# Final gate's modulation row: summed on GpSimd between heads instead of on VectorE before the gate branch

## The diff under test

The gate row of layer 1 is no longer among the rows that VectorE sums (24 tiles of `ada_w` instead of 32 there). Its eight tiles are read into a buffer of their own (`ada3`) one at a time, and GpSimd multiplies each with its column of `silu(c)` and adds it up in `acc3`, two or three tiles after each of the first three heads. TensorE sums `acc3` over the partitions within the output projection, by a matrix of ones, so that all partitions hold the row; VectorE adds the bias, which is read broadcast into `g1_bc`. The row's way through DRAM and the `g1` matmuls between the gate branch's jobs go. In SyncE's order the gate branch's tiles stand ahead of the reloaded tokens, and ScalarE's copies follow that order.

```diff
-        ada_later = [(l, part, k) for l, part in ((0, 2), (1, 0), (1, 1), (1, 2)) for k in range(KB)]
+        ada_later = [(l, part, k) for l, part in ((0, 2), (1, 0), (1, 1)) for k in range(KB)]
...
+        END_GATE = ((0, 1), (2, 3, 4), (5, 6, 7))
...
# SyncE
-            more_to(22)
+            more_to(20)
             load_to(TI[("zb", 0)])
-            more_to(26)
-            load_to(TI[("zb", 1)])
-            more_to(4 * KB)
-            sp.wait_ge(more_used, 4 * KB)
-            sp.dma_start(b1_row[:], ada_b1.unsqueeze(0)).then_inc(c_b1, 16)
-
-            RA.wait(sp, ("v", KV_ORDER[3], 2))
+            more_to(3 * KB)
+            load_to(TI[("zb", 3)])
             load_xh(0)
-            load_to(TI[("zb", 2)])
             load_xh(1)
-            load_to(TI[("zb", 3)])
+            load_to(TI[("zb", 5)])
             sp.wait_ge(k_conv, 2 * HEADS)
             sp.dma_start(ccs[:], ccs_in).then_inc(ada_landed[2], 16)
             load_fw(0)
             load_fw(1)
+            load_to(TI[("zb", 7)])
             load_xh(2)
             load_xh(3)
-            load_to(TI[("zb", 5)])
+            load_to(TI[("wa", 0)])
             load_xh(4)
             load_xh(5)
-            sp.wait_ge(g1_ready, 1)
-            sp.dma_start(g1_dram[:].unsqueeze(0), g1_row[:]).then_inc(g1_spilled, 16)
             load_to(TI[("wa", 1)])
...
+            def load_end_gate(n):
+
+                if n:
+                    sp.wait_ge(g1_used, n)
+                sp.dma_start(ada3[:], ada_w[1, n * P:(n + 1) * P, 2 * D:3 * D]).then_inc(g1_landed, 16)
+
             for h in range(HEADS):
 
+                if h:
+                    load_to(TI[("o", 2 * h + 1)])
+                    load_end_gate(END_GATE[h - 1][1])
+                    load_to(TI[("za", 2 * h + 1)])
+                    for n in END_GATE[h - 1][2:]:
+                        load_end_gate(n)
                 load_to(TI[("za", 2 * h + 1)] + RING)
...
+                if h == 0:
+                    RA.wait(sp, ("yb", GROUPS - 1))
+                if h + 1 < HEADS:
+                    load_end_gate(END_GATE[h][0])
             sp.wait_ge(pv_done, NCH * HEADS)
             sp.dma_start(xw[:], xw_in).then_inc(c_xw, 16)
+            sp.dma_start(g1_bc[:], ada_b1.partition_broadcast(P)).then_inc(c_g1, 16)
...
# GpSimd
+            def end_gate(n):
+
+                col = c_silu[:, 0, n:n + 1]
+                pool.wait_ge(g1_landed, 16 * (n + 1))
+                if n == 0:
+                    ins = pool.tensor_scalar(acc3[:], ada3[:], col, None, ALU.mult)
+                else:
+                    pool.tensor_scalar(ada3[:], ada3[:], col, None, ALU.mult)
+                    pool.drain()
+                    ins = pool.tensor_tensor(acc3[:], acc3[:], ada3[:], ALU.add)
+                ins.then_inc(g1_used, 1)
+                end = pool.drain()
+                if n == KB - 1:
+                    end.then_inc(g1_ready, 1)
...
                 if h + 1 < HEADS:
+                    end_gate(END_GATE[h][0])
+                    low_to(("o", 2 * h + 3))
+                    end_gate(END_GATE[h][1])
                     low_to(("za", 2 * h + 3))
+                    for n in END_GATE[h][2:]:
+                        end_gate(n)
...
# TensorE
             gate_b(0)
             mod2(2)
-            pair = RA.take(pe, ("g1",))
-            pe.wait_ge(acc_done, 4)
-            for half in range(2):
-                ins = pe.matmul(pair[:, half, :], ones[:], acc[1][:, half * 512:half * 512 + 512], start=True, stop=True)
-            ins.then_inc(RA.done, 1)
...
                 half_product(m, half)
-
+                if (m, half) == (WO_AHEAD - 1, 0):
+
+                    pe.wait_ge(g1_ready, 1)
+                    for c in range(2):
+                        ins = pe.matmul(ps[3][:, c, :], ones[:], acc3[:, c * 512:c * 512 + 512], start=True, stop=True)
+                    ins.then_inc(g1_summed, 1)
+
+            pe.wait_ge(g1_read, 1)
...
# ScalarE
-            xh_high_of(0)
-            highs_to(TI[("zb", 2)])
-            xh_high_of(1)
             highs_to(TI[("zb", 3)])
             gate_b(0)
+            highs_to(TI[("zb", 5)])
+            xh_high_of(0)
+            xh_high_of(1)
+            gate_b(1)
+            highs_to(TI[("zb", 7)])
             xh_high_of(2)
             xh_high_of(3)
-            highs_to(TI[("zb", 5)])
-            gate_b(1)
+            gate_b(2)
             xh_high_of(4)
             xh_high_of(5)
-            highs_to(TI[("zb", 7)])
-            gate_b(2)
             highs_to(TI[("e",)])
             gate_b(3)
...
# VectorE
-            ada_more(16, 22)
+            ada_more(16, 20)
             conv(6)
             mod2(1)
-            ada_more(22, 26)
+            ada_more(20, 24)
             conv(7)
-            ada_more(26, 32)
...
-            xh_low_of(0)
-            xh_low_of(1)
             mod2(2)
             gains(2, SCALE1, 1)
-            pair = RA.wait(dve, ("g1",))
-            dve.wait_ge(c_b1, 16)
-            dve.tensor_tensor(g1_row[:], flat(pair)[0:1], b1_row[:], ALU.add).then_inc(RA.out(("g1",)), 1)
-            dve.drain().then_inc(g1_ready, 1)
-            for g in range(2, FG):
+            for g in range(FG):
                 xh_low_of(g)
...
+                if m == 0:
+                    dve.wait_ge(g1_summed, 1)
+                    dve.wait_ge(c_g1, 16)
+                    dve.tensor_tensor(g1_bc[:], g1_bc[:], flat(ps[3]), ALU.add)
+                    dve.drain().then_inc(g1_read, 1)
```

More of the change, by code:

```diff
@@ L267, in program @@
         wmask = r("wmask", [P, NQ])
-        b1_row = at("b1_row", [1, D], F32, W2)
-        g1_row = at("g1_row", [1, D], F32, W2)
         r = Region(KVB, KVA)
@@ L320, in program @@
         yf_lo = at("yf_lo", [P, KB, NW], F32R, Z_AT)
-        y_hi = at("y_hi", [P, KB, NW], F32R, W2)
+        r = Region(W2, END)
+        y_hi = r("y_hi", [P, KB, NW], F32R)
+        ada3 = r("ada3", [P, D])
+        acc3 = r("acc3", [P, D])
         r = Region(spare, spare_end)
@@ L363, in program @@
         v_dram = nc.dram_tensor("v_scratch", [2, P, NCH, DH], F32)
-        g1_dram = nc.dram_tensor("g1_scratch", [D], F32)
         jobs_s = []
@@ L388, in program @@
         jobs_a += [("rows",)]
-        jobs_a += [("zb", 0), ("mod2", 2), ("g1",)] + [("zb", i) for i in range(1, GROUPS)]
+        jobs_a += [("zb", 0), ("mod2", 2)] + [("zb", i) for i in range(1, GROUPS)]
         jobs_f = [("cf", 0), ("cf", 1), ("e",)]
@@ L506, in program @@
         acc_done = sem("acc_done")
-        c_b1, g1_ready, g1_spilled = sem("c_b1"), sem("g1_ready"), sem("g1_spilled")
+        g1_landed, g1_used, g1_ready, g1_summed, g1_read = [sem(n) for n in ("g1_landed", "g1_used", "g1_ready", "g1_summed", "g1_read")]
         xh_high, xh_low = sem("xh_high"), sem("xh_low")
@@ L716, in _ @@
             sp.dma_start(inv[:], inv_in.rearrange("g n -> (g n)").partition_broadcast(P)).then_inc(c_cm, 16)
-            sp.wait_ge(g1_spilled, 16)
-            sp.dma_start(g1_bc[:], g1_dram[:].partition_broadcast(P)).then_inc(c_g1, 16)
             for i in range(RING_LATE):
@@ L1451, in _ @@
                     if g == 0:
-                        act.wait_ge(g1_spilled, 16)
+                        act.wait_ge(more_used, 3 * KB)
+                        RA.wait(act, ("mod2", 2))
                     if g >= 2:
@@ L2137, in _ @@
             dve.wait_ge(c_last, 16)
-            dve.wait_ge(c_g1, 16)
             dve.drain()
```

## The computation

```python
for l in range(2):
    mod_x = jax.nn.silu(c) @ ada_w[l] + ada_b[l]             # (1024,) @ (1024, 3072)
    shift_x, scale_x, gate_x = jnp.split(mod_x[:, None, :], 3, axis=-1)
    hx = _rmsnorm(x, norm_g[l]) * (1 + scale_x) + shift_x
    # layer 0: q, k, v, o, z_a, u_b, z_b, gates = hx @ win
    #   y_a: 4 heads of mLSTM, gated by sigmoid(o) and silu(z_a)
    #   y_b = _fourier_mix(u_b, fw) * silu(z_b)
    #   y = concatenate([y_a, y_b]) @ wout
    # layer 1: pooling mixer, gate z, wout
    x = x + gate_x * y
return _rmsnorm(x, final_g)
```

## The kernel as it stood

| what | value |
|---|---|
| median of 2 runs | 838.14 us (838.12 to 838.16) |
| the profiled execution's own time | 836.37 us |
| its span, slowest core (6) | 834.7 us (cores: 826.6 to 834.7) |
| TensorE matmul busy | 786.9 us (94%) |
| VectorE busy | 475.9 us (57%) |
| ScalarE busy | 303.5 us (36%) |
| GpSimd busy | 242.2 us (29%) |
| chain that ended last: TensorE, VectorE, DMA | 51%, 17%, 13% |
| reads of `ada_w` tiles by `ada1` | 32, from 137.8 to 323.3 us |

### One profiled run, no edit

How to read it: one execution, slowest core, us unless ns; L and a number is a source line. 1 busy time by engine, 2 the same in 40 slices (tenths; PEclk the granted TensorE clock), 3 DMA queues, 4 the chain that set the end, 5 groups by cost and what they waited for, 6 DMA issues and landing times.

```text
span 834.7 us, 12984 instructions; the slowest of 8 cores (826.6 to 834.7 us)
## 1 busy us (share of the span) xinstructions
PE 786.9 (94%) x4692; PEld 685.3 (82%) x4692; DVE 475.9 (57%) x608; ACT 303.5 (36%) x473; POOL 242.2 (29%) x175
## 2 busy tenths in 40 slices
PE   4889999999989999699999999999999999999996
PEld 2558899898989899689988687797796899999882
DVE  2939524695575465417553677487487645399102
ACT  4724310322361112634345646356275144221001
POOL 0011110411244411430043745725527456200000
PEclk9989999999999899899999999999999999999998
DMA  8993337336843454833222025034030334899960
GB/s 249 338 309 121 126 101 228 101 127 168 222 129 126 148 180 129 285 144 127 89 78 100 2 75 202 2 101 177 2 125 27 99 126 127 264 336 327 341 241 26
DMA packets 35163, 129.86 MB, mean 156 GB/s; under 512 B 3842, under 2 KB 5514, under 8 KB 33948
## 3 DMA queue, kind: packets, MB, share of 16 engines
q1 hardware_dynamic: 34524, 123.78, 45.7%
q10 hardware_dynamic: 576, 5.24, 2.2%
HBM read 116.95 MB, written 12.06 MB: 155 GB/s over the span
## 4 chain that ended last, share of the span: by engine, by line
PE 51%; DVE 17%; DMA 13%; POOL 4%; DVEq 4%; issue 3%; ACT 3%; POOLq 2%; ACTq 1%; SPq 1%
PE ps L796 10%; PE ps L798 9%; PE ps L797 9%; DMA ada<-in_ada_w 5%; DMA w_raw<-in_tiles 4%; PE ps L1240 3%; PE ps L1099 3%; POOL w_lo L482 3%; DVE acc L1628 3%; PE ps L1210 3%; PE ps L896 2%; DMA v_scratch<-v_tok 2%; PE ps L1106 2%; PE ps L1223 2%; POOLq L774 2%
## 5 line engine op out<-in xcount | busy, mean ns | idle before, releaser
L482 POOL TENSOR_TENSOR w_lo<-w_raw,w_hi 128x1024 fp32r<-128x1024 f32 x65 | 161.0, 2484 | 414.8 <-ACT w_hi L1261 411.9
L1261 ACT ACTIVATE w_hi<-w_raw 128x1024 fp32r<-128x1024 f32 x74 | 76.4, 1054 | 65.1 <-DMA w_raw<-in_tiles 49.4
L796 PE MATMUL ps<-hw,w_hi 128*128 128x368 f32 (+1 forms) x256 | 89.5, 350 | 8.4 <-POOL w_lo L482 7.9
L796 PE MATMUL ps<-w_hi,h_hi 128*128 128x256 f32 (+1 forms) x320 | 91.6, 286 | 0.6 <-POOL w_lo L482 0.6
L798 PE MATMUL ps<-w_hi,h_lo 128*128 128x256 f32 (+1 forms) x320 | 91.0, 284 | 0.0
L797 PE MATMUL ps<-w_lo,h_hi 128*128 128x256 f32 (+1 forms) x320 | 90.9, 284 | 0.0
L797 PE MATMUL ps<-hw,w_hi 128*128 128x368 f32 (+1 forms) x256 | 86.3, 337 | 0.0
L798 PE MATMUL ps<-hw,w_lo 128*128 128x368 f32 (+1 forms) x256 | 86.2, 337 | 0.0
L1099 PE MATMUL ps<-p_buf,v_tok 128*128 128x368 f32 (+7 forms) x320 | 74.2, 377 | 3.1 <-DVEq L2027 2.7
L1099 PEld LDWEIGHTS ps<-p_buf,v_tok 128*128 128x128 f32 x320 | 53.6, 190 | 27.3 <-issue 9.3
L1628 DVE SCALAR_TENSOR_TENSOR acc<-ada,c_silu,acc 128x1024 f32<-128x1024 f32 x28 | 45.0, 1608 | 35.3 <-DMA ada<-in_ada_w 32.6
(11 more groups left out here) (270 smaller groups left out, 1594.3 us busy)
## 6 DMA issues: line engine op xcount, KB each, us to landing
w_raw<-in_tiles SPq DMA_DIRECT2D x74, 512.0 KB, 3.8
w_two<-in_tiles SPq DMA_DIRECT2D x28, 1024.0 KB, 19.3
ada<-in_ada_w SPq DMA_DIRECT2D x32, 512.0 KB, 4.5
ada_buf<-in_ada_w SPq DMA_DIRECT2D x16, 512.0 KB, 18.9
x_raw<-in_x_tok SPq DMA_DIRECT2D x8, 512.0 KB, 13.7
st_scratch<-st SPq DMA_DIRECT2D x16, 192.0 KB, 7.3
v_raw<-st_scratch SPq DMA_DIRECT2D x6, 512.0 KB, 6.2
xh_scratch<-xh_t SPq DMA_DIRECT2D x6, 512.0 KB, 3.5
```

The costliest lines, as they stand in the source:

```text
L482: return eng.tensor_tensor(w_lo[s][:], w_raw[s][:], w_hi[s][:].bitcast(F32), ALU.subtract)
L796: pe.matmul(dst, ah, bh, start=start, stop=False)
L1261: act.activation(w_hi[SLOT[n]][:], w_raw[SLOT[n]][:], ACT.Copy).then_inc(w_high, 1)
```

## Measured

The kernel now needs 1.1% more time.

The changed kernel took 846.03 us (median of 11 executions) where the kernel before took 838.45 us beside it (median of 10). The ratio is 1.0114, with a 95% interval of 1.0074 to 1.0155: slower by about 1.1%. One die was disturbed in some executions of both kernels; the ratio leaves these out.

A forecast was written before the change was run, and what follows sets the result against it. Where the change acts, TensorE was taken to bound the kernel, except for one hole. The terms 8.6 - 0.5 - 0.7 gave 7.4 us saved, so 830.7 us was forecast, range 826 to 836.

The forecast's parts named there:

- The gate branch's hole: Gate branch, third gate tile issued late: 6.3 us of TensorE hole and 2.3 us of low clock, 8.6 us expected back.
- Waits that come back in the gate branch: Gate branch: SyncE still waits for each pair's slots, so some 0.5 us of waits may come back.
- The pause after head 0: After head 0: GpSimd's added work ends the low part near 501.5 us, about when TensorE asks; 0.7 us lost.
- the pauses after heads 1 and 2: After later heads: two blocks to split instead of eight, so GpSimd's 11.4 us of idle time should hide the work.
- The way to a slower kernel: After three heads: low parts 4 us late, 2.3 us clock loss each, 19 us, 848.5 us; slower by over 2%: 0.03.

## Afterwards

### Why the prediction was wrong

**The main cause of the measured outcome.** GpSimd sums the gate row in passes that read SBUF, and the second tile of each pause between heads lands 4.2 us after GpSimd is ready for it, because there is one buffer. So the passes run late. After heads 1 and 2 they, and the low part right behind them, then meet VectorE's work on tensors in SBUF, which TensorE waits for, and hold it up (a product of 128x736 took 2.83 us beside GpSimd's add instead of 0.93); after head 0 they push the `za` tile's low part back. The three stretches from one head's first sum to the next's got 14.3 us longer together (178.0 to 192.3 us), against 6.1 us gained in the gate branch; the other stretches grew by 1.7 us. With a second buffer, so that the second tile is read before the pause, and the same sums, the three stretches took 181.8 us and the kernel 837.0 us, 0.9952 of the kernel before (0.9912 to 0.9992). The 3.8 us that are left there are mostly after head 0 (62.5 us against 59.9); no run took them apart.

**The gate branch's hole: right, and its size nearly so.** The forecast was that the third gate tile would be ready in time, which gives back 6.3 us of hole and 2.3 us of low clock, 8.6 us. After the change, TensorE has no wait above 0.2 us up to that gate job's end on any core; before, it was 3.3 to 8.3 us, 5.5 us in the mean. From the last copy of the values to the second gate job's copy the kernel took 29.3 us before and 19.5 us after (means over the eight cores). That is 9.8 us, of which 1.7 us are the summing matmuls that stood there and now stand in the output projection (core 6: 682.82 to 684.54 us). So about 8.1 us came back.

**Waits that come back in the gate branch: mis-sized.** Forecast 0.5 us, measured 3.7 us (9.8 us gained up to the second gate job, 6.1 us up to head 0). TensorE waits 2.4 to 4.8 us for the tile `e` of the Fourier mixer, most on core 6, and from 360 to 370 us the granted clock on core 6 is 0.86, where it was 1.00 before. In the mean of the cores TensorE still stands still for 5.7 us of this stretch (9.1 us before). The rounding of `e` stands on ScalarE behind the last two pieces of the reloaded tokens, which the new order reads last; the timeline of ScalarE after, core 6:

```profile
351.78 1.24 ACT L1458 ACTIVATE xh_hi<-xh_raw 128x1024 fp32r<-128x1024 f32 x1 [7.06 <-DMA xh_raw<-xh_scratch]
353.32 1.00 ACT L1458 ACTIVATE xh_hi<-xh_raw 128x768 fp32r<-128x768 f32 x1 [0.29 <-issue]
354.20 1.03 ACT L1293 ACTIVATE w_hi<-w_raw 128x1024 fp32r<-128x1024 f32 x1
```

ScalarE idles 7.06 us for the tokens and rounds the tile only at 354.20 us. No run took this order apart, so its share of the 3.7 us is argued from these rows alone.

**The pause after head 0: seen, but mis-sized.** The prediction had a multiply, a load and a pair ahead of the low part, which would end about when TensorE asks for it, and took 0.7 us. The mechanism was there (GpSimd waited 4.18 us for the tile), and the low part ended only 0.9 us later than forecast (22.8 us after GpSimd's last Fourier work began, core 0, forecast 21.9). What was wrong is when TensorE asks: it waited 2.6 us for it, and the stretch grew by 4.6 us. With the low parts ahead of the second tile it was 60.9 us instead of 64.5; with fills that do not read SBUF in place of the sums it was still 63.4 us. So lateness made about 3.5 us of it. A multiply also took 2.85 us instead of 2.4.

**The step that failed: the pauses after heads 1 and 2.** The prediction compared GpSimd's work with GpSimd's own idle time of 11.4 us and concluded that it would be hidden. That price of nothing failed for two reasons. First, the idle time was right (11.38 us), but the wait for the second tile, which the prediction had counted after head 0, was left out: two pairs of 4.8 us and a load of 4 us are 13.6 us by its own terms, and 15.9 us were measured. Second, it looked at when GpSimd's results are wanted, and not at what else the engine's passes touch. The two stretches grew by 4.8 and 5.0 us. With the second tile read ahead, the same passes fit into the idle time and cost 0.6 us in each. With fills of about the same length in their place, nearly as late, which write SBUF but do not read it, the two stretches were 59.9 and 60.0 us instead of 63.8 and 64.0. So it takes both, late passes and reads of SBUF. The hint was in the kernel before: after head 1 the last 128x352 operation on `q` took 2.63 us, and its like took 0.58 us, while a low part ran from 560.05 to 562.44 us. The timeline of VectorE before, core 6:

```profile
559.37 0.58 DVE L1941 SCALAR_TENSOR_TENSOR q_t<-q_raw,vec,q_t 128x352 f32<-128x352 f32 x1
559.87 0.25 DVE L1943 SCALAR_TENSOR_TENSOR q_t<-q_raw,vec,q_t 128x16 f32<-128x16 f32 x1
560.20 2.63 DVE L1941 SCALAR_TENSOR_TENSOR q_t<-q_raw,vec,q_t 128x352 f32<-128x352 f32 x1
```

**The way to a slower kernel.** The prediction gave it as low parts that come 4 us late after each of three heads, with a loss of clock each, 848.5 us, at a chance of 0.03 for slower by over 2%. The time came near that number (846.0 us). The low parts were 4.2 to 4.5 us late after heads 1 and 2 (core 6), but there TensorE mostly waited for VectorE, so the nearness is in part luck.

### What to carry to other kernels

Before work is moved to GpSimd because it is idle, look at what VectorE does at that moment: an operation of VectorE that takes two inputs from SBUF can wait for the rest of a GpSimd pass that reads SBUF (up to 2.2 us here), so the idle time that counts is the part in which VectorE reads PSUM or does not work. Count the wait for streamed input into GpSimd's work before it is set against its idle time. A second buffer for streamed input is worth more than its transfer time when it decides which phase the work lands in: here it moved the kernel from 1.0114 to 0.9952 of the time before. Cutting GpSimd's passes into short ones shortened VectorE's waits but lengthened GpSimd's total, which took back all of it (848.7 us against 846.0 us).

### What the runs showed of the hardware that was not expected

- Whether GpSimd holds up VectorE's two-input work depends on what GpSimd reads, not on its being busy. A product of 128x736 from SBUF took 0.93 us beside a GpSimd fill, and 2.83 us beside a GpSimd add of 128x1024. The Trainium skill, page "SBUF — State Buffer", section "Who interferes with whom", says the same: such an instruction contends with a GpSimd instruction that reads SBUF, "not with one that only writes it". The two rows agree with it.
- Not only operations on two tensors were held. A `tensor_scalar` of 128x368, which reads one tensor and a column, took 2.54 us beside a low part and 0.41 us otherwise; a reciprocal of 128x368 kept its 2.45 us beside a GpSimd pass.
- An operation that is held does not look idle in the profile. It is shown as busy and long, and the engine behind it is the one shown waiting.
- On GpSimd the multiply by a column, with one large input, is slower than the add with two: 2.84 us against 2.40 us for 128x1024 float32; a fill of that size takes 0.96 us in the mean. Four multiplies of 128x256 take 3.6 to 4.4 us, and four adds 2.8 to 3.3 us.
